# The group-by-group span between output projection and feed-forward: three chunks on either side in place of four

### What does this kernel compute?

```python
mix = jnp.concatenate([a, c], axis=-1) @ w_out[l]
hp = hp + rms_norm(mix, norm_post_mix[l])
...
hp = hp + rms_norm(swiglu(rms_norm(hp, norm_pre_ffn[l]), w_gate[l], w_up[l], w_down[l]),
                   norm_post_ffn[l])
...
def swiglu(x, wg, wu, wd):
    return (jax.nn.silu(x @ wg) * (x @ wu)) @ wd
```

### Which lines change?

One constant. It shortens both sides of the group-by-group span: chunks 49 to 54 in place of 48 to 55. Two other things hang on it: the first set of gate chunks gives VectorE the odd chunks 3, 5, ... 13 in place of the even ones 4, 6, ... 14 (six either way), and TensorE sums the squares of the new residual (E_HP) one chunk earlier.

```diff
-SKEW = 4
+SKEW = 3
```

### What does the profiler show before the change?

How to read it: one execution, slowest core, us unless ns; L and a number is a source line. 1 busy time by engine, 2 the same in 40 slices (tenths; PEclk the granted TensorE clock), 3 DMA queues, 4 the chain that set the end, 5 groups by cost and what they waited for, 6 DMA issues and landing times.

```text
span 498.4 us, 11364 instructions; the slowest of 8 cores (446.7 to 498.4 us)
## 1 busy us (share of the span) xinstructions
PE 477.4 (96%) x5251; PEld 182.2 (37%) x5251; DVE 373.4 (75%) x283; ACT 49.4 (10%) x123; POOL 17.0 (3%) x29
## 2 busy tenths in 40 slices
PE   4969999999999999999999999999999999999994
PEld 3533346656533333333323333334443333322232
DVE  1047903799979249939969939969689799999953
ACT  4012012400110132010001010001000110000002
POOL 3001113000100000000000000000000000000000
PEclk9989999999999999999999999999999999999998
DMA  7999999999999998999999999999999999999961
GB/s 278 410 431 425 361 343 421 425 431 402 402 430 427 427 364 320 426 431 425 425 433 419 431 426 422 426 426 423 423 427 429 420 429 426 429 427 422 420 279 64
DMA packets 16895, 199.47 MB, mean 400 GB/s; under 512 B 2107, under 2 KB 2317, under 8 KB 3648
## 3 DMA queue, kind: packets, MB, share of 16 engines
q1 hardware_dynamic: 15696, 195.57, 94.0%
q0 software_dynamic: 1008, 2.96, 1.6%
q10 hardware_dynamic: 144, 0.22, 0.2%
HBM read 197.50 MB, written 1.50 MB: 399 GB/s over the span
## 4 chain that ended last, share of the span: by engine, by line
PE 77%; DMA 11%; DVE 6%; issue 5%; SPq 1%; ACT 0%; DVEq 0%
PE ps L651 64%; DMA ring<-in_weights 11%; DVE part_b L960 5%; PE ps L671 3%; PE ps L615 3%; PE ps L574 2%; PE ps L675 1%; SPq L375 1%; DVE zg L940 0%; PE ps L845 0%; PE ps L685 0%; PE ps L829 0%; PE ps L834 0%; PE ps L700 0%; PE ps L807 0%
## 5 line engine op out<-in xcount | busy, mean ns | idle before, releaser
L651 PE MATMUL ps<-ring,xf 128*32 128x512 f32 (+1 forms) x1976 | 197.3, 557 | 0.0
L651 PEld LDWEIGHTS ps<-ring,xf 128*32 128x32 f32 x1976 | 63.4, 110 | 127.4 <-issue 127.4
L651 PE MATMUL ps<-ring,h_op 128*32 128x512 f32 x872 | 95.6, 593 | 2.2 <-DMA ring<-in_weights 2.2
L651 PE MATMUL ps<-ring,xt 128*32 128x256 f32 x1440 | 84.3, 390 | 4.9 <-DMA ring<-in_weights 4.9
L960 DVE SCALAR_TENSOR_TENSOR part_b<-ring,h_op,part_b 128x2048 f32<-128x2048 f32 x38 | 86.1, 2346 | 0.3 <-DMA ring<-in_weights 0.3
L960 DVE SCALAR_TENSOR_TENSOR part_a<-ring,xf,part_a 128x2048 f32<-128x2048 f32 (+1 forms) x36 | 75.3, 2166 | 0.0
L960 DVE SCALAR_TENSOR_TENSOR part_b<-ring,xf,part_b 128x2048 f32<-128x2048 f32 (+1 forms) x34 | 70.9, 2158 | 0.0
L651 PEld LDWEIGHTS ps<-ring,xt 128*32 128x32 f32 x1440 | 46.3, 112 | 38.9 <-DMA ring<-in_weights 5.9
L651 PEld LDWEIGHTS ps<-ring,h_op 128*32 128x32 f32 x872 | 27.6, 110 | 67.6 <-issue 60.0
L651 PE MATMUL ps<-ring,mix 128*32 128x512 f32 x336 | 37.2, 593 | 0.0
L960 DVE SCALAR_TENSOR_TENSOR xt<-ring,xt 128x1024 f32<-128x1024 f32 x22 | 26.7, 1268 | 0.0
(11 more groups left out here) (158 smaller groups left out, 208.2 us busy)
## 6 DMA issues: line engine op xcount, KB each, us to landing
ring<-in_weights SPq DMA_DIRECT2D x73, 2048.0 KB, 16.1
ring<-in_narrow SPq DMA_DIRECT2D x16, 1536.0 KB, 12.0
ring<-in_weights SPq DMA_DIRECT2D x13, 1024.0 KB, 26.9
x_p<-in_x_prev SPq DMA_DIRECT2D x1, 1024.0 KB, 19.8
ring<-in_weights SPq DMA_DIRECT2D x2, 512.0 KB, 27.4
x_q<-in_x_in SPq DMA_DIRECT2D x1, 768.0 KB, 4.9
bias<-bias_rows POOLq DMA_DIRECT2D x2, 384.0 KB, 12.0
gain<-in_gains POOLq DMA_DIRECT2D x1, 768.0 KB, 21.7
```

Source lines behind the costliest of these rows:

```text
L651: mm = nc.tensor.matmul(acc(s_, g)[GN * j:GN * j + GN], operand(s_, g, k), slot_of(c)[:, at:at + n], start=opens, stop=k == last and not ( ...
```

### How fast was the old version?

| | before |
|---|---|
| median of 3 runs | 500.44 us (499.81 to 500.76) |
| the profiled execution's own time | 500.19 us |
| its span (slowest core) | 498.4 us |
| spans of the working cores | 496.4 to 498.4 us |
| PE busy | 477.4 us (96%) |
| DVE busy | 373.4 us (75%) |
| DMA queue of the weights, share of 16 engines | 94.0% |
| bytes moved, mean rate | 199.47 MB, 400 GB/s |
| granted TensorE clock, working cores | 0.991 to 0.993 |

### What did the forecast say?

Weight transfers, for which TensorE waits late, were taken to bound the kernel: 500.4 - 1.7 = 498.7 us, with some tenths of stall possible. Forecast 498.8 us, between 497.9 and 500.3; chance 0.70 of faster by over 0.2%.

### Did it help?

The edit hardly moved the run time (-0.31%).

| | before | after |
|---|---|---|
| median, measured side by side | 500.17 us (6 runs) | 498.42 us (497.92 to 498.75, 6 runs) |
| ratio | | 0.9969 (95% interval 0.9955 to 0.9984) |
| span of the profiled execution | 498.4 us | 496.7 us |
| spans of the working cores | 496.4 to 498.4 us | 496.3 to 496.7 us |
| PE busy | 477.4 us | 476.8 us |

The kernel is 1.75 us faster by the medians, 0.31% by the ratio. The bytes, the instructions and TensorE's busy time are the same but for 0.6 us, so the gain is in waits.

A forecast was written before the change was run, and what follows sets the result against it.

The forecast's parts named there:

- Where the time is lost: Around the change TensorE never waits, but transfers do: sync queue up to 10.1 us, about 4 us of transfer lost.
- How much earlier the slots come back: Between the last output-projection release and that of chunks 52, 53, two pieces fewer: that pair returns 1.75 us earlier.
- The pair after it: Chunks 54, 55 come back about 0.9 us earlier; their transfer queues behind a running one, opening no new gap.
- The way to the end: Late in the kernel TensorE catches up with the weight transfers and waits for them, so lost transfer time reaches the end.
- How much room TensorE has: TensorE's five late waits for weights, 2.2 us in all, limit the gain; 1.7 us pass on to the end.
- The cover of the norms: Cover for norms and turnings is one 0.875 us piece shorter each; after C's turning, a stall of some tenths possible.
- VectorE: At the first gate chunks, VectorE starts its sums on odd chunks about as much earlier as it needs.
- The way to a slower kernel: All three turnings stall, 2.6 us; first gate pair 0.9 us later, kernel 501.3 us; chance 0.05 for slower by over 0.2%.

### Why the prediction held, and where it was off

The main cause: taking three gate chunks group by group in place of four (the head of the span) gives the ring slots of the first two gate chunks, 52 and 53, back 1.7 us earlier. The DMA queue of the weights, which on the slowest core has run dry by then (0 GB/s from 188 to 189 us before), refills 1.7 us earlier, and TensorE, which waits for weights at the end of the kernel, is done 1.7 us earlier. From the request that follows the return of chunks 50 and 51, the last of the output projection, to the one that follows 52 and 53 it is 8.8 us after and 10.5 us before. With the gate's side alone cut to three the kernel took 497.50 us against 499.89. Of these 2.4 us some 1.4 to 1.7 are the edit's: the spans of the working cores gather about two values, by when a core comes to this place, and they went from about 496.4 and 498.2 us to 495.0 and 496.5. The rest goes with fewer executions in which one of the four cores was in the late group (2 of 6 against 21 of 28), as the time is that of the slowest core. With the output projection's side (the tail) alone cut it took 499.96.

- **Where the time is lost.** The prediction said that TensorE is never idle around the change but the transfers are, about 4 us of them. It is so: with the change, the rates of 138 and 374 GB/s in the ten microseconds from 185 us became 259 and 426 (426 GB/s being the undisturbed mean), a loss of 2.0 us in place of 4.0. The Trainium skill, "DMA: Bandwidth & Descriptors", section "Anatomy of one DMA — SWDGE (gpsimd) path", says that DMA engines do not wait on semaphores; the wait happens on the issuing sequencer before it sends the transfer off. The trace agrees: the 10.1 us stood at the sync queue, the pair asked for ahead of that wait, at 178.0 us, landed 10.5 us later, and from 188 to 189 us the rate was 0.
- **How much earlier the slots come back.** It counted TensorE's pieces (one group of one chunk, 0.875 us) between the return of chunks 50 and 51 and that of 52 and 53, found two fewer, and said 1.75 us. Measured: 1.7 us. It gave the output projection's side no share, since what is taken by group there is done before chunks 50 and 51 are given back. With that side alone cut to three the ratio was 1.0003 (0.9991 to 1.0014).
- **The pair after it.** It said that chunks 54 and 55 come back 0.9 us earlier and that this opens no new gap. With the change their request did go out 0.9 us earlier (189.3 us against 190.2). With the gate's side alone it went out 12.2 us after the one that follows chunks 50 and 51, as before, and the gain was as large. So nothing of the gain is seen to come from this pair.
- **The way to the end.** It said that the lost transfer time reaches the end, because TensorE waits for weights late in the kernel. The requests for weights from 440 to 460 us landed after 26.8 us in place of 28.4 (medians), and TensorE's start after its last wait for weights came 1.7 us earlier. With five gate chunks by group it came 1.5 us later than before, and the kernel took 501.82 us against 499.89.
- **How much room TensorE has: mis-sized.** The prediction took TensorE's waits for weights after 195 us as the profile lists them, 2.2 us in five, as the most that could be gained. That term is too small. In the late stage pairs land every 4.90 us, and 40 records are shown as 4.50 us of work with 0.40 us of waiting; but in the chain of waits 48 records in a row take 5.29 us, and so 40 take 4.4, and in a long row (160 records from 465.54 us to TensorE's next work at 482.73) 40 take 4.3. So each listed wait leaves out about 0.2 us, an estimate from these rows; the ends of matmuls in the profile are modelled. With it, five waits make 3.2 us. It changed nothing here, as 1.7 us fits under either; with five gate chunks by group the listed 3.2 us in seven waits make 4.6 us by the same reckoning, 1.4 us more than before, where the list shows 1.0.
- **The cover of the norms: too cautious.** After the turning of group C one piece of group B is left before TensorE takes group C, and ScalarE must have copied the turned residual by then. The prediction warned that the piece is barely above that copy, so that some tenths might be lost, and set 498.8 us where its own sum gave 498.7. No stall came. ScalarE's copy ended at 184.6 us, and TensorE came to group C at about 184.8. The margin held, but is only some 0.2 us, read from modelled ends.
- **VectorE.** It said that VectorE starts its sums about as much earlier as it needs. VectorE did start its sums 0.9 us earlier (184.6 against 185.5), yet the sync queue's waits now have one of 2.0 us put down to VectorE's sums. It costs nothing that can be measured: the same request then waited 2.4 us more for TensorE, and went out at 194.0 us, earlier than the 195.0 of before, and from the request that follows chunks 50 and 51 to TensorE's last start it was as short as with the gate's side alone, where no such wait is listed (285.9 and 286.2 us).
- **The way to a slower kernel** (the turnings of all three groups stall TensorE, 501.3 us) did not come about: in the chain of waits TensorE's pieces follow each other end to end.

The predicted 498.8 us stands beside 498.42 measured. By the ratio, the change is worth 0.31% or 1.55 us, by the side-by-side medians 1.75 us, and the sum said 1.7. The median of one kernel moves by some tenths with how many of its executions have a core in the late group, so these three agree within the noise.

### What carries over to other kernels?

Taking a few chunks group by group gives the latency chain cover, but a slot comes back only after the last group. So count the work between two neighbouring returns: that is the time for which the prefetch must live on what it has already asked for. Of the two sides, only the one on which that count changed was worth shortening here. A hole in the prefetch cost the end even 250 us before it, because the transfers then ran at their full rate and TensorE waited for them a little at the end. The sum of those late waits, with what the modelled ends of the matmuls leave out, bounds what closing the hole can give: once they are gone, the weights are no longer what the end waits for. No run here came to that bound.

### What did the runs show of the hardware?

- A working core held 425 to 426 GB/s from 195 to 445 us, on all four working cores of the traces of before, of the change and of the gate's side cut alone, and 426 to 427 GB/s with five gate chunks by group. The Trainium skill, "DMA: Bandwidth & Descriptors", section "Specifications", gives 435 GB/s as the fabric's ceiling and about 358 GB/s as HBM's limit for one core, which is the bandwidth of a stack divided by two cores. The trace lies 2% under the first and well above the second. In this kernel the neighbouring cores load no weights (core 0: 0 GB/s from 20 us on).
- The same kernel reaches the same request at different times on different cores: 176.1, 176.4, 178.0 and 177.5 us on cores 1, 3, 5 and 7 of before. TensorE's waits for weights in the first 170 us differ by as much between cores 1 and 5 (3.1 and 4.9 us), but core 3, with 4.4 us, is early too, so these waits are not shown to be the whole reason. In the traces of all six kernels the request lies between 175.9 and 178.0 us. From that request to TensorE's last start all four need 287.1 to 287.5 us; with the change they need 285.7 to 285.9. So a change of 0.3% is read better from such a stretch than from whole spans: core 1 spans 496.5 us before and 496.4 after, having started the stretch 1.7 us later.
